# Waiting for the identity alone, and a rebuilt end of the convolution, in a two-layer streaming encoder

**Profile.** The page is one execution under the profiler, slowest core; times in us unless marked ns, Lnnn a source line. Parts: engine busy times, 40 slices in busy tenths (PEclk is TensorE's granted clock), DMA queues, the critical chain, the costliest instruction groups (busy, mean ns, idle before and its releaser), DMA issues.

```text
span 1268.3 us, 20822 instructions; the slowest of 8 cores (1251.5 to 1268.3 us)
## 1 busy us (share of the span) xinstructions
PE 1128.4 (89%) x7081; PEld 624.7 (49%) x7152; DVE 601.2 (47%) x1118; ACT 444.1 (35%) x919; POOL 354.6 (28%) x343
## 2 busy tenths in 40 slices
PE   1899989899899876799999999999999999359996
PEld 1544444444444333344455666666666666224442
DVE  1221147557467645287651223222232226369996
ACT  1211145245356445132231222222222222256674
POOL 1220112222122222100000354333443338024564
PEclk9999989999899887799999999999999999779998
DMA  9995684314404400974346499755677555951334
GB/s 138 132 152 73 102 117 67 45 23 68 67 1 68 63 5 6 233 186 159 140 100 105 78 157 143 126 91 90 105 115 124 90 90 119 155 191 68 109 108 166
DMA packets 104307, 132.41 MB, mean 104 GB/s; under 512 B 6574, under 2 KB 93230, under 8 KB 99150
## 3 DMA queue, kind: packets, MB, share of 16 engines
q0 software_dynamic: 66448, 69.54, 39.4%
q1 hardware_dynamic: 37756, 61.54, 15.8%
HBM read 172.03 MB, written 29.70 MB: 159 GB/s over the span
## 4 chain that ended last, share of the span: by engine, by line
PE 72%; DVE 8%; issue 7%; DMA 6%; ACT 5%; POOL 0%; DVEq 0%; ACTq 0%; SPq 0%; POOLq 0%
PE psA L602 23%; PE pg L722 9%; PE pa L722 9%; PE pb L722 9%; PE pC L705 9%; PE pc L734 5%; DMA xb<-xcat 3%; DMA cs<-cst 2%; PE pE L790 2%; DVE zt L1182 2%; ACT P L835 1%; DVE x32e L975 1%; PE pS L619 1%; ACT P L833 1%; DVE rD L1083 1%
## 5 line engine op out<-in xcount | busy, mean ns | idle before, releaser
L602 PE MATMUL psA<-W,B 128*128 128x512 bf16 x867 | 209.7, 398 | 6.1 <-DVE SG L1061 2.4
L602 PEld LDWEIGHTS psA<-W,B 128*128 128x128 bf16 x896 | 88.3, 102 | 115.2 <-issue 27.9
L1289 POOL TENSOR_TENSOR E<-cmask,wpolys 128x1152 bf16<-128x1152 bf16 x64 | 133.7, 2120 | 0.4
L602 PE MATMUL psA<-B,W 128*128 128x512 bf16 (+1 forms) x752 | 128.1, 325 | 4.5 <-DVE SG L1061 2.4
L722 PE MATMUL pa<-x1T,cw 128*128 128x368 bf16 (+1 forms) x768 | 127.4, 319 | 0.3 <-issue 0.3
L722 PE MATMUL pg<-x1T,cw 128*128 128x368 bf16 (+1 forms) x768 | 125.8, 316 | 0.0
L722 PE MATMUL pb<-x1T,cw 128*128 128x368 bf16 (+1 forms) x768 | 125.8, 316 | 0.0
L790 PE MATMUL pE<-Wk,G 128*128 128x512 bf16 x500 | 110.7, 379 | 6.2 <-DVE x32e L975 3.8
L1257 POOL TENSOR_TENSOR B<-og,SG 128x256 bf16<-128x256 f32 (+1 forms) x76 | 48.1, 632 | 198.5 <-DVE og L1087 163.9
L705 PE MATMUL pC<-W,B 128*128 128x512 bf16 x419 | 96.2, 383 | 3.5 <-POOL B L1257 2.9
L722 PEld LDWEIGHTS pa<-x1T,cw 128*128 128x128 bf16 x768 | 75.2, 98 | 43.4 <-issue 0.4
(11 more groups left out here) (137 smaller groups left out, 1439.7 us busy)
## 6 DMA issues: line engine op xcount, KB each, us to landing
cw<-cwin POOLq DMA_DIRECT2D x16, 1536.0 KB, 15.6
W<-wina POOLq DMA_DIRECT2D x20, 1024.0 KB, 17.2
x32c<-xcat SPq DMA_DIRECT2D x9, 1024.0 KB, 5.0
x1s<-x32c SPq DMA_DIRECT2D x9, 1024.0 KB, 4.4
x32e<-x1s SPq DMA_DIRECT2D x8, 1024.0 KB, 5.0
y_p<-x32e SPq DMA_DIRECT2D x8, 1024.0 KB, 3.9
W<-waout POOLq DMA_DIRECT2D x3, 2048.0 KB, 18.4
xb<-xcat POOLq DMA_DIRECT2D x10, 512.0 KB, 12.7
```

Source lines behind the costliest of these rows:

```text
L602: ins = pe.matmul(psA[c % 2][:, 0:cols], lhsT=lhsT(kk), rhs=rhs(kk), start=(kk == 0), stop=(kk == 15))
L1289: pool.tensor_tensor(out=E4[k % NE][:], in0=cmask[:].unsqueeze(1).broadcast_to([128, 36, 32]), in1=wpoly[:, k, :].unsqueeze(2).broadcast_t ...
```

**Old kernel.**

| | before |
|---|---|
| median of 3 runs (range) | 1268.73 us (1265.88 to 1268.73) |
| profiled execution | 1269.38 us, span 1268.3 us of the slowest core |
| spans of the 8 cores | 1251.5 to 1268.3 us |
| TensorE busy | 1128.4 us (89%) |
| VectorE / ScalarE / GpSimd busy | 601.2 / 444.1 / 354.6 us |
| chain that ended last | TensorE 72%, VectorE 8%, issue 7%, DMA 6%, ScalarE 5% |
| mean granted TensorE clock, by core | 0.958 to 0.963 |

**Task.**

```python
# layer 0: attention (window of 128 frames), layer 1: convolution module
def conv_project(x, w_in):
    h = x @ w_in
    a, b, g = jnp.split(h, 3, axis=-1)
    return a * jax.nn.sigmoid(b), g

def conv_tail(u_padded, g, w_dw, b_dw, ln_g, ln_b, w_out):
    c = lax.conv_general_dilated(u_padded, w_dw[:, None, :].astype(u_padded.dtype),
                                 window_strides=(1,), padding='VALID',
                                 dimension_numbers=('NWC', 'WIO', 'NWC'),
                                 feature_group_count=CONV_CH)
    c = layer_norm(c + b_dw, ln_g, ln_b)
    return (jax.nn.silu(c) * jax.nn.silu(g)) @ w_out

# each layer: x <- layer_norm(alpha * x + mixer(x)); D_MODEL = CONV_CH = 2048, width 31
```

**Patch.** The identity has a semaphore of its own. The first key group stands ahead of the second frame tile, and the second weight block is loaded later. In the last channel tile all projections come before the remaining older convolutions; the state transposes stand between these in four parts; the Up shuffle of the last tile is issued before the results of tiles 13 and 14. There are eight `cst` buffers in place of four. The statistics are made in `pR` itself, by Ln and Exp in place of Sqrt and reciprocal, one phase first, with the other three after two scaled tiles; the stream frames' statistics are kept apart. Part of the output weights waits for the last `Up`, the rest for all results. The first output tile runs over all four column groups for each channel tile.

```diff
 def conv_order(ct):
     if ct == 15:
         d = [("c", 56 + b) for b in range(4)]
-        return [("a", 0), ("b", 0), c[0], ("a", 1), ("b", 1), c[1], ("a", 2), c[2], ("b", 2), c[3],
-                ("g", 0), d[0], ("g", 1), d[1], ("g", 2), d[2], d[3]]
+        return [("a", 0), ("b", 0), c[0], ("a", 1), ("b", 1), c[1], ("a", 2), ("b", 2), ("g", 0), ("g", 1), ("g", 2),
+                c[2], c[3], d[0], ("u", 0), d[1], ("u", 1), d[2], ("u", 2), d[3], ("u", 3)]
...
     for i in range(10):
-        if i < 9:
+        if i == 1:
+            ev.append(("x", 1))
+        if 1 <= i < 9:
             ev.append(("x", i + 1))
         tok("k", 0, i)
...
     def sync_engine():
-        for dst, src in ((ident32[:], identd), (cosT[:].rearrange("p a b -> p (a b)"), cosd),
+        sp.dma_start(out=ident32[:], in_=identd).then_inc(ident_ld, 16)
+        for dst, src in ((cosT[:].rearrange("p a b -> p (a b)"), cosd),
...
+                k = (4 * ct + b) % 8
+                sp.dma_start(out=cs[ct % 2][b], in_=cst[k][:]).then_inc(c_st[k], 16)
...
-            if ct >= 1:
+            if 1 <= ct < 14:
                 results_back(ct - 1)
-        results_back(15)
-
-        sp.wait_ge(g_pe, 48)
-        sp.dma_start(out=lnGe[:], in_=plgd[1]).then_inc(lne_ld, 16)
+        for ct in (13, 14, 15):
+            results_back(ct)
...
         load_xe(0)
-        sp.wait_ge(sum_pe, 4)
+        sp.dma_start(out=lnGe[:], in_=plgd[1]).then_inc(lne_ld, 16)
+        sp.wait_ge(sum_pe, 5)
         load_xe(1)
-        sp.dma_start(out=lnBe[:], in_=plbd[1]).then_inc(lne_ld, 16)
-
-        sp.wait_ge(ut_act, 1)
+
+        sp.wait_ge(ut_act, 4)
...
+        load_xe(2)
         sp.wait_ge(ut_st, 192)
-        load_xe(2)
+        sp.dma_start(out=lnBe[:], in_=plbd[1]).then_inc(lnb_ld, 16)
...
+                elif part == "u":
+
+                    if r == 0:
+                        pe.wait_ge(u_dve, 48)
+                    for c in range(4 * r, 4 * r + 4):
+                        ins = pe.transpose(out=pU[:, c * 128:(c + 1) * 128], in_=utail[:, c, :], identity=ident32[:])
+                    ins.then_inc(ut_pe, 1)
...
         for s in range(4):
-            pe.matmul(pst[s][0][:, 0:NC], lhsT=pmask[:, s, :], rhs=S1[:], start=True, stop=True)
-            pe.matmul(pst[s][1][:, 0:NC], lhsT=pmask[:, s, :], rhs=S2[:], start=True, stop=True).then_inc(sum_pe, 1)
-
-        pe.wait_ge(mr_dve, 2)
-        for ct in range(16):
-            ins = pe.transpose(out=pU[:, ct * 128:(ct + 1) * 128], in_=utail[:, ct, :], identity=ident32[:])
-        ins.then_inc(ut_pe, 1)
-
-
-        pe.wait_ge(mr_dve, 4)
+            pe.matmul(pR[s][:, 0:256], lhsT=pmask[:, s, :], rhs=S2[:, 0:256], start=True, stop=True)
+            pe.matmul(pR[s][:, 256:512], lhsT=pmask[:, s, :], rhs=S1[:, 0:256], start=True, stop=True).then_inc(sum_pe, 1)
...
+            if n == 0:
+
+                for kk in range(16):
+                    if kk in (0, 5, 8, 11, 14):
+                        pe.wait_ge(co_ld[(0, 5, 8, 11, 14).index(kk)], 16)
+                    if kk % 4 == 0:
+                        pe.wait_ge(h_pool, kk // 4 + 1)
+                    for cg in range(4):
+                        ins = pe.matmul(pE[cg][:], lhsT=h_tile(kk), rhs=Wk[kk][:, cg * 512:(cg + 1) * 512],
+                                        start=(kk == 0), stop=(kk == 15))
...
+        act.activation(out=warm[:], in_=epst[:], func=AF.Ln)
         squared_mean(0)
+        reciprocal_deviation(0)
+        act.activation(out=warm[:], in_=epst[:], func=AF.Silu)
+        swish(0)
+        swish(1)
         for s in range(1, 4):
             squared_mean(s)
...
-        dve.wait_ge(const_ld, 160)
+        dve.wait_ge(ident_ld, 16)
...
-                if p in (2, 4):
-                    load_wa(1, p // 2 - 1)
+                if p == 3:
+                    load_wa(1, 0)
                 if p == 6:
+                    load_wa(1, 1)
                     load_wa(2, 0)
                     load_wa(2, 1)
...
         pool.wait_ge(g_pe, 48)
+        pool.wait_ge(up_ld[0], 96)
         load_cout(2, Wk9[:, 0:3, :], 8, 11)
         load_cout(3, Wk9[:, 3:6, :], 11, 14)
+
+        for i in range(2):
+            pool.wait_ge(c_ld[i], 512)
         load_cout(4, Wk9[:, 6:8, :], 14, 16)
```

More of the change, by code:

```diff
@@ L278, in build_nc @@
     x1T, p = sb("x1T", [128, 16, 4, 272], BF, oB1)
[L279 to L286, removed]
+    sq, m2 = [], []
     for i in range(2):
@@ L289, in build_nc @@
         sq.append(t)
+    pm = p
+    for i in range(4):
+        t, p = sb("m2_%d" % i, [128, 256], F32, oB1 + 32768 + 1024 * i if i < 2 else pm + 1024 * (i - 2))
+        m2.append(t)
+    sms, p = sb("sms", [128, 4, 2, 16], F32, p)
+    m2s, p = sb("m2s", [128, 4, 16], F32, p)
+    rs, p = sb("rs", [128, 4, 16], F32, p)
+    mrs, p = sb("mrs", [128, 4, 16], F32, p)
+    warm, p = sb("warm", [128, 1], F32, p)
+    assert p <= oB2
     G4, p = sb("G4", [128, 16, 4, 272], BF, oB2)
@@ L301, in build_nc @@
     cst = []
-    for i in range(4):
+    for i in range(8):
         t, p = sb("cst%d" % i, [128, NC], BF, p)
@@ L333, in build_nc @@
     zt = [sb("zt%d" % i, [128, 16, 128], F32, pz + 8192 * i)[0] for i in range(2)]
[L334 to L343, removed]
+    assert pz + 16384 <= oW + 49152 and pcst <= pz + 16384
+    ut_sb, _ = sb("ut_sb", [64, 2048], F32, oW)
+    lnBe, _ = sb("lnBe", [128, 2048], F32, oW)
+    lnGe, p = sb("lnGe", [128, 2048], F32, pe0)
     x32e = []
     for i in range(3):
-        ut_at = p
         t, p = sb("x32e_%d" % i, [128, 2048], F32, p)
         x32e.append(t)
-    ut_sb, _ = sb("ut_sb", [64, 2048], F32, ut_at)
     stte, p = sb("stte", [128, 4, 6], F32, p)
@@ L377, in build_nc @@
     with ExitStack() as es:
-        pst = [None] * 4
-        for s in (2, 3, 0, 1):
-            pst[s] = [ps(es, "pst%d_%d" % (s, i), [128, 512], F32) for i in range(2)]
+        pU = ps(es, "pU", [64, 2048], F32)
     with ExitStack() as es:
-        ps(es, "pst23", [128, 2048], F32)
-        pU = ps(es, "pU", [64, 2048], F32)
+        pSm = ps(es, "pSm", [128, 4, 2, 16], F32)
     with ExitStack() as es:
@@ L389, in sem @@
         return nc.alloc_semaphore(name=name)
-    const_ld, lnc_ld, lne_ld, v_ld, st_ld, wp_ld = (
-        sem(x) for x in ("const_ld", "lnc_ld", "lne_ld", "vc_ld", "st_ld", "wp_ld"))
+    ident_ld, const_ld, lnc_ld, lne_ld, lnb_ld, v_ld, st_ld, wp_ld = (
+        sem(x) for x in ("ident_ld", "const_ld", "lnc_ld", "lne_ld", "lnb_ld", "vc_ld", "st_ld", "wp_ld"))
     xb_ld = [sem("xb_ld%d" % i) for i in range(3)]
@@ L405, in build_nc @@
     up_ld = [sem("up_ld%d" % i) for i in range(3)]
-    c_st = [sem("c_st%d" % i) for i in range(4)]
+    c_st = [sem("c_st%d" % i) for i in range(8)]
     us_st = [sem("us_st%d" % i) for i in range(2)]
@@ L431, in build_nc @@
     e_pool, conv_pe, c_act, s1_dve, s2_dve = (sem(x) for x in ("e_pool", "conv_pe", "c_act", "s1_dve", "s2_dve"))
-    sum_pe, m2_act, var_dve, sdv_act, r_dve, mr_dve = (
-        sem(x) for x in ("sum_pe", "m2_act", "var_dve", "sdv_act", "r_dve", "mr_dve"))
+    sum_pe, m2_act, var_dve, lnv_act, r_act, mr_dve = (
+        sem(x) for x in ("sum_pe", "m2_act", "var_dve", "lnv_act", "r_act", "mr_dve"))
+    sms_dve, m2s_act, vars_dve, lns_act, rs_act, mrs_dve = (
+        sem(x) for x in ("sms_dve", "m2s_act", "vars_dve", "lns_act", "rs_act", "mrs_dve"))
     zm_dve, zs_dve, sw_act, h_pool = (sem(x) for x in ("zm_dve", "zs_dve", "sw_act", "h_pool"))
-    rp_act, sce_act, ne_pool = sem("rp_act"), sem("sce_act"), sem("norme_pool")
+    sce_act, ne_pool = sem("sce_act"), sem("norme_pool")
     ut_pe, ut_act = sem("ut_pe"), sem("ut_act")
@@ L510, in results_back @@
                     sp.wait_ge(c_ld[ct % 2], 64 * (ct // 2))
-                sp.dma_start(out=cs[ct % 2][b], in_=cst[b][:]).then_inc(c_st[b], 16)
+                k = (4 * ct + b) % 8
+                sp.dma_start(out=cs[ct % 2][b], in_=cst[k][:]).then_inc(c_st[k], 16)
             for b in range(4):
-                sp.wait_ge(c_st[b], 16 * (ct + 1))
+                sp.wait_ge(c_st[(4 * ct + b) % 8], 16 * (ct // 2 + 1))
                 sp.dma_start(out=Cn[32 * b:32 * b + 32, ct, :, :],
@@ L774, in tensor_engine @@
-        pe.wait_ge(mr_dve, 4)
+            pe.matmul(pR[s][:, 0:256], lhsT=pmask[:, s, :], rhs=S2[:, 0:256], start=True, stop=True)
+            pe.matmul(pR[s][:, 256:512], lhsT=pmask[:, s, :], rhs=S1[:, 0:256], start=True, stop=True).then_inc(sum_pe, 1)
+        for s in range(4):
+            pe.matmul(pSm[:, s, 0, :], lhsT=pmask[:, s, :], rhs=S2[:, 264:280], start=True, stop=True)
+            ins = pe.matmul(pSm[:, s, 1, :], lhsT=pmask[:, s, :], rhs=S1[:, 264:280], start=True, stop=True)
+        ins.then_inc(sum_pe, 1)
@@ L775, in tensor_engine, with h_tile @@
+        pe.wait_ge(sms_dve, 1)
         for n, tile in enumerate(TILES_E):
             m = 32 if tile is None else 128
+            def h_tile(kk):
+                if tile is None:
+                    return hs[:, kk, :]
```

(96 more changed lines are left out.)

4 lines of the change are left out of this document (2 added, 2 removed).

**After the run.** New time over old: 0.9904, so faster.

The changed kernel took 1255.29 us (median of 4 runs, 1253.31 to 1256.11) against 1268.32 us before (4 runs, 1265.88 to 1268.73): ratio 0.9904, interval 0.9893 to 0.9916, so about 12.2 us less. The forecast had been 1244 us (1229 to 1259). The profiled execution took 1254.64 us. All ratios and traces here leave out, on both sides, executions in which the cores of one die ran long at a lower granted clock, while the times given for the experiments are medians of all their executions.

A forecast was written before the change was run, and what follows sets the result against it. TensorE was taken as the bound nearly everywhere, so gains come only where it stands still: 1268.7 - 5 (start) - 20 (end, 22 less 2) = 1244 us, range 1229 to 1259.

The forecast's parts named there:

- The start: forecast 5 us: Kernel start: waiting for the identity alone starts the transposes and fourth tile's load earlier; 5 us, perhaps 7.
- the key group of 5.03 us then fits before the second tile: Kernel start: the first key group runs before the second frame tile, transposed at 28.24 us, if its weights have landed.
- last one forecast at 1104 us: Kernel end: last convolution result back at about 1104 us, with three round trips still following one another on SyncE.
- ScalarE and VectorE being freed of the buffers: Kernel end: with eight buffers for ScalarE, the sums no longer wait for a store; no separate size given.
- the 3.6 us of state transposes: Kernel end: convolution-state transposes, 3.6 us, taken off the stretch where TensorE is idle.
- the last weights, issued only then, at about 1114; the first output tile ends near 1119: Kernel end: weights issued after the last result land near 1114 us; first output tile ends near 1119, not 1141.
- 20 us from the end: Kernel end: first output tile ends 22 us earlier, less 2; later output tiles are TensorE-bound and keep their time.
- The two microseconds taken off for the slow clock and for waits: Kernel end: 2 us deducted from the 22 for the slow clock and a wait for residual tile or gain.
- The strongest way to the other side: Kernel end: 18 us stores put last result near 1137, first output tile 10 us later; 1275 us; slower given 0.03.

**Why the forecast had the direction right and the size of the end wrong.**

**The main cause.** The kernel became 12.2 us faster by two things. The start alone (the identity waited for by itself, the first key group ahead of the second frame tile) brought 5.7 us (ratio 0.9955). Almost all of the rest came from one wait: holding back the last 1 MB of output weights until the convolution's results are back. With that wait taken out and all else of the change kept, the kernel took 1263.1 us (ratio 0.9949), only 0.8 us less than with the start alone; with that wait alone put into the kernel before, it took 4.2 us less (0.9967). In the four kernels with it, the last result was asked for 19.9 to 20.4 us after the last convolution product, and in the four without it after 25.6 to 26.7. Without that wait, eight result buffers, the new order of the last channel tile, the statistics in PSUM and the first output tile over four column groups together brought about 0.8 us, which is within the intervals; none of them was timed by itself. With them the wait was worth 5.7 us and without them 4.2, which the intervals do not tell apart.

The traces show where the wait works. The last result stores landed only when the weight load issued before them had landed: on each core of the eight kernels, 0.2 to 3.2 us behind it. With 4 MB of weights under way the longest of the last four stores took 17.4 us on the mean of the cores, with 3 MB 10.9 us. Why a store of 70 KB lands with the load beside it, and not sooner, no run here shows.

**The start: forecast 5 us, measured 5.7.** Right in size. The step "the key group of 5.03 us then fits before the second tile" held: on core 1 the group ran from 23.90 to 29.3 us, the second tile's transposes began at 30.70. Not foreseen: ScalarE's own wait for the other constants (until 20.06 us) is what kept the first key group from starting at about 12 us.

**The results: last one forecast at 1104 us, the start not counted; measured 1103.75 us on core 2 with the start in it.** That the numbers agree is luck. On that core the start had brought 4.4 to 6.4 us, so the forecast took 13 us from this stretch (1116.9 to 1104) where it gave 7 to 9; on the mean of the cores 20.1 us passed from the last convolution product to the last result, against 25.6 before, 5.5 us less. The cause was named rightly, transfers of weights beside the small stores, but 3 MB of the 4 still ran beside them, and only the last store became shorter (17.4 to 10.9 us; the one before it took 11.3 us before and 12.0 after). The forecast had also counted on ScalarE and VectorE being freed of the buffers. That did not matter: with four buffers and the wait the results came just as soon (20.0 us). And the 3.6 us of state transposes, taken off this stretch, may have come back in part, which no run separates: from the first product of the attention projection to the last convolution product it took 566.1 us, against 563.5 with the start alone.

**The step that failed: "the last weights, issued only then, at about 1114; the first output tile ends near 1119".** The forecast took 20 us from the end and the end gave about 6.5 (12.2 less the start's 5.7). The weights' last eight products went at 1122.14 us on core 2, 18 us behind the issue and not 10, and the second output tile started at 1126.80, both with the start's gain in them. The two microseconds taken off for the slow clock and for waits were too few. Two chains ended there together. One is the 1 MB itself, beside the residual tiles and the layer norm's gain: with gain, later residual tiles and state outputs held back it landed in 9.1 us and not 17.5 (means of the cores). The other had been left out of the sum altogether: ScalarE and VectorE make the statistics of three phases and a third scaled tile between the last result and the first residual add, 22.1 us. It had been there to read: in the kernel before, that stretch took 24.3 us and lay in the chain of waits. Moving the statistics alone changed nothing that can be told (0.9897 against 0.9904), since the weights still held the tile; sending the weights early alone lost the gain of holding them back. With the statistics first, GpSimd's first gates ahead of its wait, and gain and second residual tile behind the last weights, the kernel took 1246.0 us (0.9820), with 12.5 us from result to residual add: the forecast of 1244 us is nearly reached by a kernel without those waits, not by the change as it was made.

**The ScalarE functions.** The change replaces Sqrt and a VectorE reciprocal by Ln and Exp. The Trainium skill, page "ScalarE: Activation LUTs", section "Table sets: the hidden batching unit", says that Ln followed by Exp needs one table load. The trace agrees: on core 1 one load of 1.28 us stands before the first of the three later phases' Ln, at 1114.73 us, and none before their Exp. It lies on the 22.1 us chain only because the work was put behind the last result.

**The strongest way to the other side** (three result stores in a row of 18 us each, 1275 us) did not come: even with all the weights sent at once only the last of them took 17.4 us, the one before it 12.1, and the last result came 6.6 us later than in the changed kernel.

**What to carry to other kernels.**

When small transfers close a chain and bulk loads run beside them, hold back the part of the bulk that is needed last; here 1 MB held back brought the last result 6 us sooner, where more buffers and a better order brought none. Then count what stands behind the released result on every engine, in program order, and what else is issued at the same moment: the held-back load itself took 17.5 us beside other transfers and 9.1 with those held back in their turn. If two chains end together, removing one shows nothing, so an experiment has to remove both before either is called harmless.

**What the runs showed of the hardware that was not expected.**

- Small stores beside bulk loads landed with the bulk. In each of the 64 core traces (eight kernels, eight cores) the last four result stores, 70 KB each, landed 0.2 to 3.2 us behind the last weight load issued before them, and the store ahead of these landed 0.2 to 4.3 us behind the first. The Trainium skill, page "DMA: Bandwidth & Descriptors", section "Queues, rings and completion order", says that a DMA engine goes round the queues it has work for, packet by packet. The runs fit that only in part: on core 2 of the kernel before, a store issued at 1078.4 us landed at 1088.5, 3.3 us ahead of the first load, so it did pass the bulk; but the last ones did not, and took 17 to 18 us.
- Identical cores of one execution differed by 17 us before (1251.5 to 1268.3 us), and the start of the last convolution product by 11.5 us (1073.7 to 1085.2). Which core is slow changes: in four executions of the changed kernel core 1 took 1253.6, 1254.9, 1253.1 and 1241.0 us.
- In the idle stretch of the changed kernel (1089 to 1104 us, core 1) the granted clock was 0.50, the lower level, and still 0.50 in the first 2.5 us of products behind it; in the 11 us after that it was 0.99 (core 2). The first 56 products of the first output tile took 13.53 us, 242 ns each; on the same core in the next tile, at 1.00, 63 products took 13.56 us, 215 ns each. The time lost to the lower level there is about 1.5 us.
